# Last FFN by tokens: the hidden tile is cut into high and low parts before the turn, and the parts are turned by products with a rounded identity

### Which function is being tuned?

```python
def _swiglu(x, w_gate, w_up, w_down):
    return (jax.nn.silu(x @ w_gate) * (x @ w_up)) @ w_down

# the end of each of two layers, D_MODEL = 1024, D_FF = 2816
x = _layer_norm(ALPHA * x + 0.5 * _swiglu(x, ffn2_w_gate, ffn2_w_up, ffn2_w_down), ln3_g, ln3_b)
```

### What does the change do?

Each tile j is now cut while tokens are still on the partitions: ScalarE rounds `h_tok` into `h_sp` and VectorE subtracts for the low part. TensorE then turns four small tiles a pair (two tiles, high and low) with ordinary fp32r matmuls against an identity that was rounded once, and ScalarE copies all four out of PSUM in one instruction (`take_h`). VectorE no longer reads PSUM here. On ScalarE the rounding of tile j stands between the two weight blocks of tile j and waits for `h_raw` of that same tile; on VectorE the low part stands behind the second block; TensorE's `turn_h` for a pair waits for `h_cut` of both its tiles. The places of `turn_h` among the products stay.

```diff
--- before.py
+++ after.py
@@ -240,6 +240,8 @@
 
         ht = at("ht", [FC, 2, TOK], F32R, 0)
         gate_tok, h_tok = at("gate_tok", [2, P], F32, 2 * MG), at("h_tok", [4, P], F32, 2 * MG + 8 * P)
+        h_sp = [at("h_sp0", [2, 2, P], F32R, 2 * MG + 24 * P), at("h_sp1", [2, 2, P], F32R, used_up + 24 * D)]
+        ident_r = sb("ident_r", [TOK], F32R)
 
         norm_rows = [at(f"norm_rows{i}", [2, D], F32, used_up + 8 * D * i) for i in range(2)]
         assert used_up + 16 * D <= gates_at + 12 * D
@@ -266,6 +268,7 @@
         added, stats_ready, var_tok, std_tok = sem("added"), sem("stats_ready"), sem("var_tok"), sem("std_tok")
         rs_tok, centred, y_ready = sem("rs_tok"), sem("centred"), sem("y_ready")
         gu_half, gu_ready, gate_half, gate_sum = sem("gu_half"), sem("gu_ready"), sem("gate_half"), sem("gate_sum")
+        ident_ready, h_cut, ht_ready = sem("ident_ready"), sem("h_cut"), sem("ht_ready")
         silu_done, h_raw, h_hi, h_lo = sem("silu_done"), sem("h_raw"), sem("h_hi"), sem("h_lo")
 
         last_plain = sem("last_plain")
@@ -299,6 +302,10 @@
         def turned_pair(b):
 
             return bank[b][:, 0:2 * TOK].rearrange("p (c t) -> p c t", c=2)
+
+        def turned_h(b):
+
+            return bank[b][:, 0:4 * TOK].rearrange("p (j s t) -> p j s t", j=2, s=2)
 
         def blocks2(l):
 
@@ -638,9 +645,15 @@
             def token_ffn(fb):
                 prime(ACT.Silu)
 
-                def round_h(k):
+                def round_h(j):
+                    act.wait_ge(h_raw, fb * FC + j + 1)
+                    if j >= 4:
+                        act.wait_ge(h_turned, (j - 4) // 2 + 1)
+                    nc.scalar.activation(h_sp[j // 2 % 2][0:TOK, j % 2, 0, :], h_tok[0:TOK, j % 4, :], ACT.Copy).then_inc(h_hi, 1)
+
+                def take_h(k):
                     act.wait_ge(h_turned, k + 1)
-                    nc.scalar.activation(ht[:, 2 * k:2 * k + 2, 0, :], turned_pair(2 + k % 2), ACT.Copy).then_inc(h_hi, 2)
+                    nc.scalar.activation(ht[:, 2 * k:2 * k + 2, :, :], turned_h(2 + k % 2), ACT.Copy).then_inc(ht_ready, 2)
 
                 for j in range(FC):
                     ng = AT["g", fb, j]
@@ -649,13 +662,14 @@
                         act.wait_ge(h_raw, fb * FC + j - 1)
                     nc.scalar.activation(gate_tok[0:TOK, j % 2, :], bank[j % 2][0:TOK, 0:P], ACT.Silu).then_inc(silu_done, 1)
                     prep_after(ng)
+                    round_h(j)
                     if j % 2 and j > 1:
-                        round_h((j - 3) // 2)
+                        take_h((j - 3) // 2)
                     prep_after(ng + 1)
                     if j == FC // 2:
                         act.wait_ge(y_ready, pairs)
                         nc.scalar.activation(x_tok[0:TOK, :], y_tok[0:TOK, :], ACT.Copy, scale=ALPHA).then_inc(x_tok_ready, 1)
-                round_h(FC // 2 - 1)
+                take_h(FC // 2 - 1)
                 prime(ACT.Sqrt)
 
                 for k in range(pairs):
@@ -880,6 +894,8 @@
             for l in range(L):
                 ffn(2 * l)
                 act.wait_ge(cst_in, 32)
+                if l == 0:
+                    nc.scalar.activation(ident_r[0:TOK, :], ident[0:TOK, 0:TOK], ACT.Copy).then_inc(ident_ready, 1)
                 norm(l, 0)
                 mix(l)
                 if l < L - 1:
@@ -991,24 +1007,19 @@
                         prep_after(AT["d", fb, m, 2])
 
             def token_ffn(fb):
-                def rest_of_h(k):
-                    dve.wait_ge(h_hi, fb * FC + 2 * k + 2)
-                    nc.vector.tensor_tensor(ht[:, 2 * k:2 * k + 2, 1, :], turned_pair(2 + k % 2),
-                                            ht[:, 2 * k:2 * k + 2, 0, :].bitcast(F32), ALU.subtract).then_inc(h_lo, 2)
+                def rest_of_h(j):
+                    dve.wait_ge(h_hi, fb * FC + j + 1)
+                    hj = h_sp[j // 2 % 2][0:TOK, j % 2, :, :]
+                    nc.vector.tensor_tensor(hj[:, 1, :], h_tok[0:TOK, j % 4, :], hj[:, 0, :].bitcast(F32), ALU.subtract).then_inc(h_cut, 1)
 
                 for j in range(FC):
                     ng = AT["g", fb, j]
                     prep_after(ng)
                     dve.wait_ge(silu_done, fb * FC + j + 1)
-                    if j >= 4:
-
-                        dve.wait_ge(h_turned, (j - 4) // 2 + 1)
                     nc.vector.scalar_tensor_tensor(out=h_tok[0:TOK, j % 4, :], in0=gate_tok[0:TOK, j % 2, :], scalar=0.5,
                                                    in1=bank[j % 2][0:TOK, P:2 * P], op0=ALU.mult, op1=ALU.mult).then_inc(h_raw, 1)
-                    if j % 2 and j > 1:
-                        rest_of_h((j - 3) // 2)
                     prep_after(ng + 1)
-                rest_of_h(FC // 2 - 1)
+                    rest_of_h(j)
                 for k in range(pairs):
                     for p in range(3):
                         for i in range(2):
@@ -1479,11 +1490,13 @@
                 def turn_h(k):
                     bank_read(2 + k % 2, k)
                     if k >= 2:
-                        pe.wait_ge(h_lo, fb * FC + 2 * k - 2)
-                    pe.wait_ge(h_raw, fb * FC + 2 * k + 2)
-                    for j in (2 * k, 2 * k + 1):
-                        last = nc.tensor.transpose(bank[2 + k % 2][:, j % 2 * TOK:(j % 2 + 1) * TOK], h_tok[0:TOK, j % 4, :],
-                                                   ident[0:TOK, 0:TOK])
+                        pe.wait_ge(ht_ready, 2 * k - 2)
+                    pe.wait_ge(h_cut, 2 * k + 2)
+                    pe.wait_ge(ident_ready, 1)
+                    for j in range(2):
+                        for s in range(2):
+                            last = nc.tensor.matmul(turned_h(2 + k % 2)[:, j, s, :], h_sp[k % 2][0:TOK, j, s, :], ident_r[0:TOK, :],
+                                                    start=True, stop=True)
                     last.then_inc(h_turned, 1)
 
                 for j in range(FC):
@@ -1511,7 +1524,7 @@
                         w = two_blocks(AT["d", fb, 2 * k, p])
                         for j in range(j0, j1):
                             if k == 0:
-                                pe.wait_ge(h_lo, fb * FC + j + 1)
+                                pe.wait_ge(ht_ready, j + 1)
                             last = product(out_of(4 + k), (ht[:, j, 0, :], ht[:, j, 1, :]), w(j - j0), j == 0, j == FC - 1)
                         last.then_inc(blk_done, 2)
 
```

### What did one profiled run look like?

How to read it: one execution, slowest core, us unless ns; L and a number is a source line. 1 busy time by engine, 2 the same in 40 slices (tenths; PEclk the granted TensorE clock), 3 DMA queues, 4 the chain that set the end, 5 groups by cost and what they waited for, 6 DMA issues and landing times.

```text
span 996.6 us, 20295 instructions; the slowest of 8 cores (990.7 to 996.6 us)
## 1 busy us (share of the span) xinstructions
PE 951.6 (95%) x6702; PEld 921.7 (92%) x6702; DVE 691.1 (69%) x1062; ACT 549.2 (55%) x942; POOL 106.4 (11%) x136
## 2 busy tenths in 40 slices
PE   6999999999999999999999999999999899878996
PEld 5999999999998899989999999999998789768896
DVE  4544444455687677887777678777768887877886
ACT  5434343324456675556656456666655677655773
POOL 0000000012540000160000034000013600000000
PEclk9999999999999999999999999999999999989998
DMA  9965544553575448647777867777774987979993
GB/s 261 326 177 145 150 142 132 156 138 106 175 212 164 138 132 205 176 146 222 228 229 208 239 168 222 218 225 226 234 222 130 288 255 219 300 217 323 329 302 133
DMA packets 61909, 204.77 MB, mean 205 GB/s; under 512 B 9648, under 2 KB 11056, under 8 KB 61536
## 3 DMA queue, kind: packets, MB, share of 16 engines
q1 hardware_dynamic: 61808, 203.48, 69.0%
HBM read 201.78 MB, written 1.80 MB: 204 GB/s over the span
## 4 chain that ended last, share of the span: by engine, by line
PE 81%; DVE 5%; issue 5%; DMA 3%; DVEq 2%; ACT 2%; SPq 1%; ACTq 0%; POOL 0%; POOLq 0%
PE psum L1403 28%; PE psum L1393 12%; PE psum L1394 11%; PE psum L1395 11%; PE psum L1405 11%; DMA raw<-in_w 3%; DVE wl L905 2%; PE psum L1402 2%; ACT wh L556 1%; PE psum L1726 1%; PE psum L1583 1%; DVEq L909 1%; PE psum L1711 1%; PE psum L1585 1%; PE psum L1678 1%
## 5 line engine op out<-in xcount | busy, mean ns | idle before, releaser
L905 DVE TENSOR_TENSOR wl<-raw,wh 128x1024 fp32r<-128x1024 f32 (+1 forms) x370 | 445.7, 1213 | 180.3 <-ACT wh L556 175.3
L556 ACT ACTIVATE wh<-raw 128x1024 fp32r<-128x1024 f32 (+1 forms) x370 | 378.9, 1035 | 161.8 <-PE psum L1395 92.1
L1403 PE MATMUL psum<-xs,wh 128*128 128x400 f32 (+3 forms) x1040 | 310.1, 366 | 7.5 <-DVE xs L1137 4.0
L1405 PE MATMUL psum<-xs,wl 128*128 128x200 f32 (+3 forms) x910 | 230.7, 253 | 0.0
L1403 PEld LDWEIGHTS psum<-xs,wh 128*128 128x128 f32 x1040 | 189.6, 189 | 15.3 <-issue 14.7
L1405 PEld LDWEIGHTS psum<-xs,wl 128*128 128x128 f32 x910 | 174.4, 192 | 0.1
L1393 PE MATMUL psum<-xs,wh 128*128 128x326 f32 x368 | 116.2, 316 | 9.3 <-DVE xs L1358 8.4
L1394 PE MATMUL psum<-xs,wh 128*128 128x326 f32 x368 | 115.8, 315 | 0.0
L1395 PE MATMUL psum<-xs,wl 128*128 128x326 f32 x368 | 115.1, 313 | 0.0
L1403 PE MATMUL psum<-hs,wh 128*128 128x400 f32 x352 | 104.0, 366 | 0.0
L1393 PE MATMUL psum<-wh,xs 128*72 128x256 f32 x272 | 79.0, 290 | 6.7 <-DVE h_tok L1006 3.6
(11 more groups left out here) (214 smaller groups left out, 1492.6 us busy)
## 6 DMA issues: line engine op xcount, KB each, us to landing
raw<-in_w SPq DMA_DIRECT2D x346, 512.0 KB, 5.2
raw<-in_w SPq DMA_DIRECT2D x32, 384.0 KB, 4.4
cst<-in_cst SPq DMA_DIRECT2D x1, 1363.0 KB, 17.5
x<-in_x SPq DMA_DIRECT2D x4, 326.0 KB, 7.6
norm_rows<-in_rows SPq DMA_DIRECT2D x2, 576.0 KB
raw<-in_w SPq DMA_DIRECT2D x8, 128.0 KB, 7.2
mem<-in_mem SPq DMA_DIRECT2D x2, 512.0 KB, 13.9
mks<-in_mks SPq DMA_DIRECT2D x2, 256.0 KB, 3.1
```

The costliest lines, as they stand in the source:

```text
L556: nc.scalar.activation(wh[:, slot(b), 0:cols], raw[:, b % NR, 0:cols], ACT.Copy).then_inc(w_hi, 1)
L905: nc.vector.tensor_tensor(wl[:, slot(b), part], raw[:, b % NR, part], wh[:, slot(b), part].bitcast(F32), ALU.subtract).then_inc(w_lo, 1)
L1403: out = nc.tensor.matmul(both, w[0], v, start=first, stop=last)
L1405: out = nc.tensor.matmul(bank[b][:, 0:n], w[1], v[:, 0, :], start=False, stop=False)
```

### How fast was the old version?

| what | value |
| --- | --- |
| time, median of 3 | 1000.99 us (1000.99 to 1001.05) |
| the profiled execution: its own time, its span | 998.13 us, 996.6 us |
| PE, DVE, ACT busy over the span | 95%, 69%, 55% |
| gate and up tiles of the last FFN, 888 to 960 us: PE, DVE, ACT busy | 66.9, 56.8, 49.0 of 72 us |
| the same stretch: granted TensorE clock, DMA busy, rate | 0.98, 1.00, 316 GB/s |
| down products and last norm, 960 to 997 us: PE busy, granted clock, DMA busy | 28.3 of 37 us, 0.93, 0.57 |

### What was expected?

The prediction took DMA loads to bound the hidden tiles before, and a serial ring across engines after the change: 1001 us plus 33 (ring), 10 (lower clock) and 2 (last turn) gives 1046 us, range 1028 to 1064 us.

### Faster or slower?

The edit cost 5.8% of the run time.

The changed kernel takes 1058.95 us (median of 4, 1057.74 to 1060.43) beside 1001.02 us for the kernel before on the same chip: ratio 1.0578, 95% interval 1.056 to 1.0596. It is slower by 58 us. The forecast was 1046 us. In the runs of the experiments further down, some executions of each kernel, of the one before too, took 1.8 to 11% longer with some cores at a lower granted clock; times and ratios there are those of the other executions.

A forecast was written before the change was run, and what follows sets the result against it.

The forecast's parts named there:

- the ring: Hidden tiles: silu, weight copies, subtractions, rounding, turn and product run serially, 9.8 us a pair instead of 6.7, +33 us.
- the lower clock: TensorE's product after some 3.5 us idle in each pair runs at slower matmul steps: about 1 us a pair, +10 us.
- The loads set the pace before, and the added work is small: Hidden tiles: DMA fully busy sets 3.36 us a tile; added small ScalarE and VectorE steps take under 1 us a pair.
- About 2 us behind the tiles: Before the last turn TensorE waits some 2 us more; the down products stay as they are.
- The way to the other side: Hidden tiles: six blocks prepared ahead and ScalarE's 20.2 us idle absorb the order; time stays 1001 us; within 0.2%: chance 0.05.

### Why the forecast had the right direction and was too low

The main cause of the measured slowdown is the order of the new steps, not their work: ScalarE rounds a hidden tile before it copies that tile's second weight block, VectorE takes the low part behind that block, and TensorE's turn stands ahead of its next product. With all of the change's instructions kept and only moved a tile later, the 22 tiles took 67.2 us, as before the change (68.8 us), and the kernel 1003.1 us beside 998.0 us. As written, they took 123.6 us.

The parts, as means of eight cores, each read from one run to the next:

| step | 22 tiles, us | added |
| --- | --- | --- |
| before the change | 68.8 | |
| changed, but the turn a tile later: the order on ScalarE and VectorE alone | 92.75 | 24.0 |
| changed, with TensorE's idle time filled: the turn in the ring, at the full clock | 102.4 | 9.6 |
| changed: the lower clock on top | 123.6 | 21.2 |

- **The loads set the pace before, and the added work is small.** Right, with TensorE close behind. DMA was fully busy in the stage (TensorE 66.9 of 72 us), ScalarE had idled 20.2 us for TensorE, and with all the new steps a tile later the tiles ran at that pace again with DMA's share at 1.00.
- **A serial ring of about 9.8 us a pair instead of 6.7, worth 33 us.** Right. With the clock held up by filling products, a pair took 102.4 / 10.5 = 9.75 us, and the ring cost 33.6 us (102.4 - 68.8). ScalarE's queue shows it most plainly: ahead of each of its 22 roundings it waited for VectorE's multiply, 40.3 us in all, while the next weight copy stood behind it. The Trainium skill says on the page "TensorE: Matmul & The Clock Gate", section "Architectural detail: the array is 16× 32×32, not 1× 128×128", that the queues of ScalarE and VectorE are strictly first in, first out. The trace agrees: in one pair of the changed kernel the multiply ended at 957.1 us, the rounding started at 957.24, and the second weight copy only at 957.75.
- **The lower clock, about 1 us a pair, 10 us in all.** This is the step that failed, by its size: it measured 21.2 us, 2.0 us a pair. The idle time came as foreseen, 3.5 us ahead of the turn, and the matmuls behind it stepped by 0.21 us instead of 0.12, the 1.2 GHz level instead of 2.4. But 1 us is only some ten of the product's 24 matmuls at 0.09 us more each. On the profiled core the ten turns within the tiles were followed in alternation by 23 to 27 and by 12 to 16 matmuls at the lower level. In every other pair that is nearly the whole product or all of it, 5.4 us instead of 2.9 in one of them, and the turn too, 0.85 us from its start to the product instead of 0.44. The trace of the kernel before already held such a stretch, from which the forecast took only the first step: behind its idle time of 2.52 us, 16 matmuls ran at the lower level (916.48 to 919.92 us), some 1.5 us lost. In the changed kernel, filling the idle time with products that nobody reads brought the granted clock over the tiles, on the profiled core, from 0.79 to 1.00 and gave back the 21.2 us. The Trainium skill, page "TensorE: Matmul & The Clock Gate", section "HAM oscillation — how this bites in real kernels", describes a loop in which an idle time in each step lowers the clock for the step that follows, again and again; the trace agrees, with the lower level behind each of the ten waits of 3.3 to 3.8 us.
- **About 2 us behind the tiles.** Too small: 3.8 us (mean of eight cores). On the profiled core TensorE waits 2.6 us ahead of the last turn and then runs its first down products from 1019.9 to 1025.7 us at 0.21 us a matmul. Filling products ahead of that turn gave back 1.0 us of it.
- **The way to the other side, that the weights prepared ahead and ScalarE's idle time swallow the new order.** It did not come about. The six blocks ahead spare TensorE a wait for weights (one of 1.7 us is left over the tiles), but the wait of ScalarE for the multiply of the same tile and that of TensorE for its low part do not pass through the weights.

The three terms were forecast as 33, 10 and 2 us; the runs give 33.6, 21.2 and 3.8. The measured 1059 us lies within the range of 1028 to 1064 us and 13 us above the forecast, nearly all of it the term of the clock. The first multiply came 2.3 us later in the changed kernel's profile than in that of the kernel before, but 0.1 us earlier, 1.2 us earlier and 0.6 us later in the profiles of the three kernels with the steps moved, the idle time filled and the turn moved, which run the same code up to there, so nothing is made of it.

### What carries over to other kernels?

Before adding a step to an engine's queue, ask what it waits for and what stands behind it: a step that waits for another engine's work on the same tile stops everything behind it, weight preparation too, and done a tile later, as here, it can leave the pace of the tiles as it was. Walk the whole ring through all engines, from one turn to the next, and compare its length with the pace that bounds the stage now. If TensorE idles in that ring, look whether the product behind the idle time lies in the ring as well, and count it at the lower clock: here between half of it and all of it ran there. Follow a stretch of slow matmuls in the trace to its end before putting a price on it.

### What did the runs show of the hardware?

- With the turn alone a tile later TensorE waited 20.2 us for the multiply over the tiles, in 19 pieces of at most 1.5 us, and the granted clock was 0.98: one stretch of some 14 matmuls ran at the lower level. In the changed kernel it waited 35.4 us for the low part in ten pieces of 3.3 to 3.8 us, each with a stretch at the lower level behind it, and the clock was 0.79. Whether the length of the pieces or their sum made the difference was not separated.
- With all the new steps a tile later, four turning products of rounded parts took 0.36 to 0.39 us from the first start to the start of the next product, at the full clock; the two transposes before the change took 0.34 us at the median (0.09 to 0.47 us). So the products add some 0.03 us a pair on TensorE where nothing waits; behind a short wait they took 0.44 us. The Trainium skill, page "Perfetto Trace Analysis", section "Transposes", advises transposes over ordinary matmuls for turning; here, with the turn out of the ring, the products cost nothing that the 22 tiles show (67.2 us beside 68.8).
